# A decoder block on eight cores: weights in long runs requested after the first rows, both first tiles transposed together, feed-forward rows transposed by DMA

## The chip, the cores and the metric

The kernel runs on all 8 cores of one Trainium2 chip. Each core computes two of the sixteen sequences, alone; nothing is exchanged between cores. The metric is the time of the slowest core in microseconds (us).

## The reference

One decoder block on x (16 sequences, 2048 tokens, 1024 channels, float32). The parts that matter here:

```
h    = rmsnorm(x, norm_mix)
P    = h @ w_in                     # 1024 x 6424, cut by columns into
                                    # retention q, k, v, g; nsa q and three K/V pairs; gates; ga, gb
y_a  = silu(g) * groupnorm(retention(q, k, v)) @ w_ret_o
y_b  = nsa(...) @ w_nsa_o           # compressed, selected and window attention
x    = x + (sigmoid(ga) * y_a + sigmoid(gb) * y_b) @ w_out
h    = rmsnorm(x, norm_ffn)
a, b = split(h @ w_up)              # 1024 x 5632
x    = x + (gelu(causal_conv3(a)) * b) @ w_down
out  = rmsnorm(x, norm_final)
```

## The kernel before, in words

A core has 4096 tokens (two sequences), worked in 16 tiles of 256 tokens, each of two halves of 128. There are three passes, each a block of its own with a list of labels called `order`. All five engines walk the same list and take from it what is theirs, so the list fixes the order on each engine, and semaphores tie the engines together.

**Pass A** (`pass_a`, line 262) does the first norm, the projections of the retention, its chunks, the keys and values, and the merge gate ga. For a half tile ScalarE squares and sums the rows (label `sq`), GpSimd makes the reciprocal root, VectorE writes the normed bfloat16 rows (`xn`), TensorE transposes them in eight 128x128 blocks into a PSUM bank of its own (`tr`), and ScalarE copies them into hTA. The list begins with the four `sq`; then tile 0 is normed, transposed and projected to q and k, then tile 1 the same; then v of both tiles, then g of both. From there on tile t's retention runs with tile t+1's projections as filling. The third tile's `sq` comes first in the filling of tile 1.

Weights are float32 in DRAM and are cast to bfloat16 by loads on GpSimd's queue (`load`, line 226: load n waits until load n-8 has landed; `landed` makes an engine wait for the first so many). Six loads of 512 columns each (q, k, v0, v1, g0, g1) fill the arena AR as [128, 8, 3072], with runs of 512 elements, and stand ahead of everything on that queue; after the fourth `sq` come the keys/values (wkv), the gate (wga) and w_ret_o (wro). From tile 2 to 13 the queue copies w_up, w_down and the later passes' weights, cast, from DRAM into DRAM scratch. w_up is read there in runs of 128 elements.

SP's queue carries x, small constants and the stores: x of both first tiles, gmix and ident, then xi, zeta, dmt, gng, b1 and posf, then four pairs of small constants into KCM (4 partitions) and VCO (127 partitions, 33 bfloat16 each), then, as the list goes, the stores of hT, k, vs, vw, and x of the next tiles. TensorE and VectorE start on gmix and ident (`s_const` 32).

**Pass B** is the sparse attention and the merge; the change does not touch it.

**Pass F** (`pass_f`, line 1570) is the feed-forward part. Per tile it does 22 `up` steps (a and b products of 8 matmuls each), conv, gelu and product on ScalarE and VectorE, then four `down` products of 22 matmuls. The rows of tile t+1 are normed at steps 18 and 20 of tile t (`xn`, three buffers). Their `tr` (eight transposes on TensorE, line 1666, and ScalarE's copy, line 1703) stand between the downs of tile t: one after the first, one after the second. SP loads x1 (`sq` label) and stores the output (`fin` label). Before its walk it loads x1 of two tiles, gff, cw, cb, gfin, the up blocks 14 to 21, and w_down. Seven PSUM banks rotate among the products; the eighth holds the transposes.

Of the kernel before, what the change touches and what calls it, by code (L numbers as in the profile page):

```python
# [7 lines left out]
F32 = mybir.dt.float32  # L8
# [12 lines left out]
    0, 512, 1024, 2048, 3072, 3584, 3712, 3840, 3968, 4096, 4224, 4352, 4376, 5400)  # L21
TT = 256
# [97 lines left out]
class Prog:  # L120
# [16 lines left out]
    def build(self):  # L137
        nc = self.nc
        self.x = self.din("x", [NTOK, D])
        self.w_in = self.din("w_in", [D, N_IN])  # L140
        self.w_up = self.din("w_up", [D, 2 * DFF])
# [6 lines left out]
        self.w_ret_o = self.din("w_ret_o", [D, D])  # L148
        self.w_nsa_o = self.din("w_nsa_o", [512, D])
        self.w_out = self.din("w_out", [D, D])  # L150
        self.gng = self.din("gng", [128, 8])
        self.g_mix_row = self.din("g_mix_row", [128, D])
        self.w1 = [self.din("w1k", [2048, 256]), self.din("w1v", [2048, 256])]
        self.w2 = [self.din("w2k", [256, 64]), self.din("w2v", [256, 64])]
# [22 lines left out]
        with contextlib.ExitStack() as st, contextlib.ExitStack() as sst:  # L177
# [19 lines left out]
            self.w_c, self.n_load = 36, 53  # L197
# [6 lines left out]
            with contextlib.ExitStack() as outer:  # L204
# [9 lines left out]
                with contextlib.ExitStack() as st2, nc.psum_tensor("psbF", [128, 1024], BF16) as self.psb:  # L214
                    self.st = st2
                    self.alloc_x(3)
                    self.pass_f()
# [44 lines left out]
    def pass_a(self):  # L262
# [54 lines left out]
        for t in range(2):  # L317
            order += [("xn", t, 0), ("xn", t, 1)] + halves[t][0:6]
# [63 lines left out]
        def pe_body(eng):  # L382
# [19 lines left out]
            for lab in order:  # L402
# [10 lines left out]
                elif kind in ("q", "k"):  # L413
# [4 lines left out]
                    for dh in range(2):  # L418
                        col = (0 if kind == "q" else 512) + (2 * hh + dh) * 128
                        for kc in range(8):  # L420
                            ins = eng.matmul(bank[:, dh * TT:(dh + 1) * TT], lhsT=wr[:, kc, col:col + 128], rhs=hTs[b][:, kc, :], start=(kc == 0), stop=(kc == 7))  # L421
                    ins.then_inc(s_gen, 1)
                elif kind in ("v", "g"):
                    c, half = lab[2], lab[3]
                    col = (1024 if kind == "v" else 2048) + half * 512
# [4 lines left out]
                    for kc in range(8):  # L430
                        ins = eng.matmul(bank[:, :], lhsT=hTs[b][:, kc, cs], rhs=wr[:, kc, col:col + 512], start=(kc == 0), stop=(kc == 7))  # L431
# [8 lines left out]
                elif kind in ("ga", "ya"):  # L440
# [9 lines left out]
                    for dc in range(2):  # L450
                        col = (2 * cc + dc) * 128
                        for kc in range(8):
                            ins = eng.matmul(bank[:, dc * TT:(dc + 1) * TT], lhsT=w[:, kc, col:col + 128], rhs=rhs[:, kc, :], start=(kc == 0), stop=(kc == 7))
                    ins.then_inc(s_gen, 1)
                elif kind == "key":
# [3 lines left out]
                    for dc in range(2):  # L459
                        col = ((0, 128), (256, 512))[dd][dc]  # L460
                        for kc in range(8):
                            ins = eng.matmul(bank[:, dc * TT:(dc + 1) * TT], lhsT=wkv[:, kc, col:col + 128], rhs=hTs[b][:, kc, :], start=(kc == 0), stop=(kc == 7))
                    ins.then_inc(s_gen, 1)
                elif kind == "val":
# [4 lines left out]
                    for c0, c1, col in ((0, 128, 384), (128, 280, 640)):  # L469
                        for kc in range(8):  # L470
                            ins = eng.matmul(bank[:, c0:c1], lhsT=hTs[b][:, kc, cs], rhs=wkv[:, kc, col:col + c1 - c0], start=(kc == 0), stop=(kc == 7))
# [14 lines left out]
                elif kind == "cmp":  # L486
                    s, k = lab[2:]
                    bank = gen_bank(lab)
                    self.landed(pe, self.w_c + 4)
# [133 lines left out]
        def dve_body(eng):  # L623
# [9 lines left out]
            for lab in order:  # L633
# [3 lines left out]
                if lab == ("xn", 2, 0):  # L637
# [86 lines left out]
        def pool_body(eng):  # L724
            pool = Lane(eng, s_pool)
            pool.settle(eng.memset(mhalf[:], -0.5))
            wi = self.w_in.rearrange("(k p) n -> p k n", p=128)
            wo = self.w_ret_o.rearrange("(k p) n -> p k n", p=128)
            wu = self.w_up.rearrange("(k p) (h f c) -> k h p f c", p=128, h=2, c=128)
            us = self.wup_scr.rearrange("f p (h k c) -> k h p f c", h=2, k=8)  # L730
            for i in range(6):
                self.load(pool, i, wr[:, :, i * 512:(i + 1) * 512], wi[:, :, i * 512:(i + 1) * 512])
            for lab in order:
                kind, t = lab[0], lab[1]
                if kind == "sq":
# [19 lines left out]
                    if (t, lab[2]) == (10, 0):  # L755
                        for k in range(2):
                            for nch in range(2):
                                self.load(pool, self.w_c + 2 * k + nch, w2[k][:, nch, :], self.w2[k][nch * 128:(nch + 1) * 128, :])
                    elif (t, lab[2]) == (10, 1):
                        for k in range(2):  # L760
                            self.load(pool, self.w_c + 4 + k, self.w1_scr[k].rearrange("q (p n) -> q p n", p=16), self.w1[k].rearrange("(p q) n -> q p n", q=128))
                    elif t == 11:
# [1100 lines left out]
```

## Time and profile before

| | |
|---|---|
| three runs, us | 2517.26, 2716.65, 2815.22 (median 2716.65) |
| profiled execution, us | 2518.1 |
| its span on the slowest core, us | 2516.5 |
| TensorE busy | 2394.6 us, 95% |
| VectorE, ScalarE, GpSimd busy | 56%, 54%, 15% |
| moved by DMA | 203.47 MB, 227743 packets, 133712 of them under 512 B |

The span runs from the first to the last instruction of a core; the profiled execution's time is that plus what lies around it. The rows below are of core 1, the slowest. Engines are PE (TensorE), ACT (ScalarE), DVE (VectorE), POOL (GpSimd), SP; PEld is the weight load of TensorE. Pass A takes about the first 810 us, pass B the time to about 1555 us, pass F the rest. A transfer cast on GpSimd's queue is counted by what it writes, half of what it reads.

### The profile page before, as it was taken

Reading aid. Unit: us, or ns where it says so; the run is one execution under the profiler, and the core shown is the slowest. Engines: PE = TensorE matmul, PEld = TensorE weight load, DVE = VectorE, ACT = ScalarE, POOL = GpSimd, SP = SyncE. Lnnn points to the kernel's source line nnn. Section 1 sums busy time; section 2 is a strip of 40 time slices with the busy share of each in tenths; the row PEclk is TensorE's granted clock in tenths of the full one; section 3 lists DMA queues with packets and bytes.
Section 4 is the critical chain, followed back from the end, with each engine's and each line's share of the span. In section 5 each row is a group of like instructions: output and inputs, shape, how many; then the busy total and the mean of one; then the engine's idle time right before and its main releaser. Section 6 shows DMA issues by size and latency. Waiting matters only on the chain. (4 is left out here: it accounts for less than half of the span.)

```text
span 2516.5 us, 61379 instructions; the slowest of 8 cores (2507.9 to 2516.5 us)
## 1 busy us (share of the span) xinstructions
PE 2394.6 (95%) x21248; PEld 1765.6 (70%) x21248; DVE 1408.5 (56%) x3173; ACT 1354.9 (54%) x3180; POOL 383.2 (15%) x541
## 2 busy tenths in 40 slices
PE   5899999999998899999999996999999999999998
PEld 3577877878776566766667664777777777777776
DVE  1445545445453666576666662566666666555555
ACT  2444545445442676777777773455555555444444
POOL 2111212112011122222323231000000000000000
PEclk9999999999999899999999998999999999999999
DMA  9897896887516623333222234400111100000010
GB/s 167 128 112 104 94 117 93 104 100 105 101 50 148 190 61 85 94 88 100 61 70 77 69 94 159 145 35 35 47 56 35 35 35 35 35 35 35 35 35 35
DMA packets 227743, 203.47 MB, mean 81 GB/s; under 512 B 133712, under 2 KB 195280, under 8 KB 226416
## 3 DMA queue, kind: packets, MB, share of 16 engines
q1 hardware_dynamic: 153632, 161.66, 23.8%
q0 software_dynamic: 73808, 37.87, 15.1%
q8 instruction: 178, 2.92, 0.5%
q14 instruction: 125, 1.02, 0.2%
HBM read 180.71 MB, written 82.35 MB: 105 GB/s over the span
## 5 line engine op out<-in xcount | busy, mean ns | idle before, releaser
L1313 ACT ACTIVATE s_pe<-psf 128x512 bf16<-128x512 f32 x824 | 440.6, 604 | 149.5 <-PE psf L1236 89.0
L1686 PE MATMUL psf<-s_wdn,s_uT 128*128 128x512 bf16 x1408 | 311.4, 379 | 0.0
L1686 PEld LDWEIGHTS psf<-s_wdn,s_uT 128*128 128x128 bf16 x1408 | 136.6, 98 | 155.6
L431 PE MATMUL psf<-s_AR,s_hTA 128*128 128x512 bf16 x1024 | 233.2, 379 | 0.0
L1759 DVE SCALAR_TENSOR_TENSOR s_t<-psf,s_cw,s_t 128x256 f32<-128x256 f32 x352 | 169.5, 482 | 92.5 <-ACT s_t L1717 88.5
L1724 ACT ACTIVATE s_ge<-s_t,s_cb 128x256 f32<-128x256 f32 x352 | 178.8, 508 | 54.5 <-DVE s_t L1760 52.6
L1674 PE MATMUL psf<-s_hTF,s_AR 128*128 128x256 bf16 x1536 | 199.9, 273 | 1.2 <-ACT s_hTF L1703 1.2
L1678 PE MATMUL psf<-s_hTF,s_AR 128*128 128x256 bf16 x1536 | 199.8, 273 | 0.0
L1760 DVE SCALAR_TENSOR_TENSOR s_t<-psf,s_cw,s_t 128x256 f32<-128x256 f32 x352 | 170.3, 484 | 38.2 <-DVE s_t L1759 1.8
L1714 ACT COPY psf<-s_halo 128x2 f32<-128x2 f32 x308 | 50.2, 163 | 261.1 <-PE psf L1674 258.8
L1772 DVE TENSOR_TENSOR s_xt<-s_xt,psf 128x512 f32<-128x512 f32 x64 | 44.0, 688 | 239.2 <-PE psf L1686 239.2
L1251 PEld LDWEIGHTS bank<-s_VS,s_pe 128*128 128x128 bf16 x2176 | 127.2, 98 | 67.2 <-issue 5.5
L431 PEld LDWEIGHTS psf<-s_AR,s_hTA 128*128 128x128 bf16 x1024 | 99.4, 98 | 104.4
L1717 ACT ACTIVATE s_t<-psf,s_cw 128x256 f32<-128x256 f32 x352 | 168.8, 480 | 0.5
L1674 PEld LDWEIGHTS psf<-s_hTF,s_AR 128*128 128x128 bf16 x1536 | 150.6, 98 | 22.4 <-issue 1.5
L1678 PEld LDWEIGHTS psf<-s_hTF,s_AR 128*128 128x128 bf16 x1536 | 150.7, 98 | 17.8
L1453 POOL TENSOR_TENSOR s_ONS<-s_ONS,s_ft 128x256 f32<-128x256 f32 x128 | 96.5, 754 | 403.3 <-DVE s_ft L1412 403.1
L1251 PE MATMUL bank<-s_VS,s_pe 128*128 128x65 bf16 x2176 | 150.1, 193 | 1.9 <-DVE s_ft L1412 1.1
L1236 PE MATMUL psf<-s_QT,s_KV 100*128 100x512 bf16 (+1 forms) x412 | 148.3, 381 | 3.6 <-ACT s_pe L1313 3.1
L1767 DVE TENSOR_TENSOR s_uT<-s_ge,psf 128x256 bf16<-128x256 f32 x352 | 144.7, 411 | 7.4 <-ACT s_ge L1724 7.0
L1276 PE MATMUL psf<-s_wout,s_maTN 128*128 128x512 bf16 x512 | 126.3, 382 | 8.1 <-POOL s_maTN L1465 4.4
L421 PE MATMUL psf<-s_hTA,s_AR 128*128 128x256 bf16 x1024 | 123.0, 281 | 8.6 <-DMA s_AR<-w_in 6.8
(177 smaller groups left out, 4536.6 us busy)
## 6 DMA issues: line engine op xcount, KB each, us to landing
s_xt<-x SPq DMA_DIRECT2D x64, 512.0 KB, 7.2
x_scr<-s_xt SPq DMA_DIRECT2D x32, 512.0 KB, 4.0
s_xt<-x_scr SPq DMA_DIRECT2D x32, 512.0 KB, 5.4
out<-s_osb SPq DMA_DIRECT2D x32, 512.0 KB, 3.0
wup_scr<-w_up POOLq DMA_DIRECT2D x16, 704.0 KB, 21.8
hT_scr<-s_hTA SPq DMA_DIRECT2D x16, 512.0 KB, 19.4
ma_scr<-s_maT SPq DMA_DIRECT2D x16, 512.0 KB, 18.9
s_hTB<-hT_scr SPq DMA_DIRECT2D x32, 256.0 KB, 4.0
```

The lines of the kernel that those rows point to most:

```text
L431: ins = eng.matmul(bank[:, :], lhsT=hTs[b][:, kc, cs], rhs=wr[:, kc, col:col + 512], start=(kc == 0), stop=(kc == 7))
L1236: eng.matmul(scb[(p - 1) % 3][:, :].rearrange("p (r t) -> p r t", r=4), lhsT=KT[0:KD[g], j * 128:(j + 1) * 128], rhs=QTs[b][g][0:KD[g], :, ...
L1251: ins = eng.matmul(acc[(d - 1) % 2][:, r * 65:(r + 1) * 65], lhsT=pe_[(p - 1) % 7][:, r * 128:(r + 1) * 128], rhs=V1[:, j, g, :], start=(f ...
L1313: eng.activation(out=pe_[(p - 1) % 7][:], in_=scb[(p - 1) % 3][:, :], func=AF.Exp, scale=0.125).then_inc(s_exp, 1)
L1674: ins = eng.matmul(pa[:, 2:2 + TT], lhsT=wup[fc][:, 0, kc, :], rhs=hTs[t % 2][:, kc, :], start=(kc == 0), stop=(kc == 7))
L1678: ins = eng.matmul(pb[:, 0:TT], lhsT=wup[fc][:, 1, kc, :], rhs=hTs[t % 2][:, kc, :], start=(kc == 0), stop=(kc == 7))
L1686: ins = eng.matmul(pd[:, :], lhsT=uT[:, fc, sub * 128:(sub + 1) * 128], rhs=wdn[:, fc, half * 512:(half + 1) * 512], start=(fc == 0), stop ...
L1717: eng.activation(out=t1r[(xi[lab] - 1) % 3][:], in_=pa[:, 2:2 + TT], func=AF.Copy, scale=cw[:, fc * 3 + 2:fc * 3 + 3]).then_inc(s_t1, 1)
L1724: eng.activation(out=ger[(m - 1) % 2][:], in_=t1r[(m - 1) % 3][:], func=AF.Gelu_apprx_tanh, bias=cb[:, fc:fc + 1]).then_inc(s_ge, 1)
L1759: dve.settle(eng.scalar_tensor_tensor(out=t1[:], in0=pa[:, 1:1 + TT], scalar=cw[:, fc * 3 + 1:fc * 3 + 2], in1=t1[:], op0=ALU.mult, op1=AL ...
L1760: eng.scalar_tensor_tensor(out=t1[:], in0=pa[:, 0:TT], scalar=cw[:, fc * 3:fc * 3 + 1], in1=t1[:], op0=ALU.mult, op1=ALU.add).then_inc(s_r ...
L1767: eng.tensor_tensor(out=uT[:, fc, :], in0=ger[(m - 1) % 2][:], in1=banks[bank_of[("b", t, fc)] % 7][:, 0:TT], op=ALU.mult).then_inc(s_rd, 1)
```

## The change

- The host lays w_in, w_up, w_down, w_ret_o, w_nsa_o, w_out and the compression weights out so that each load reads one run per partition (w_in as [128, 8 x 6424], by sections; 8 x 512 elements per partition for a section of 512 columns), and the SBUF tiles take the same layout (AR as six sections; wkv in two tiles; wga and wro in two parts). w_up goes to scratch in rows of 2048 elements. There are 44 such loads for 53, as the nsa q weights and w2 need one where they needed eight and four.
- The six projection loads leave the head of GpSimd's queue: q and k are requested after the second `sq`, the other four after the fourth, both behind a wait for gmix and ident.
- At the start, both tiles are normed and transposed before the first projection: q of both, then k of both, then v and g as before.
- b1 and posf are loaded later (after the label `zt` of tile 1 on SP), and posf is cast at tile 4 instead of tile 2.
- Pass F: the label `turn` takes the place of `tr`. SP issues one DMA transpose per half tile, from xn into hTF, after waiting for xn and for the last up step of tile t-2. It stands in the list right behind `xn`, at steps 18 and 20. TensorE's transposes and ScalarE's copies are gone; `up` waits for both DMAs of its tile; the eighth bank joins the rotation. For tile 0 the two transposes stand on SP ahead of the loads of the up blocks 14 to 21 and of w_down.

The core of the diff:

```diff
+SEC = {}
+_at = 0
+for _name, _cols in (("q", 512), ("k", 512), ("v0", 512), ("v1", 512), ("g0", 512), ("g1", 512), ("kvA", 512), ("kvB", 280),
+                     ("ga0", 512), ("ga1", 512), ("nq", 512), ("gb", 1024)):
+    SEC[_name] = (_at, _cols)
+    _at += 8 * _cols
...
-        wr = self.AR[:].rearrange("p (k n) -> p k n", k=8)
-        wkv = self.sb("wkv", [128, 8, 792], BF16)
-        wga = self.sb("wga", [128, 8, D], BF16)
-        wro = self.sb("wro", [128, 8, D], BF16)
+        wr = self.AR[:].rearrange("p (i k n) -> p i k n", i=6, k=8)
+        wkv = [self.sb("wkvA", [128, 8, 512], BF16), self.sb("wkvB", [128, 8, 280], BF16)]
+        wga = self.sb("wga", [128, 2, 8, 512], BF16)
+        wro = self.sb("wro", [128, 2, 8, 512], BF16)
...
-            order += [("xn", t, 0), ("xn", t, 1)] + halves[t][0:6]
+            order += [("xn", t, 0), ("xn", t, 1)] + halves[t][0:2]
+        order += [("q", t, hh) for t in range(2) for hh in range(2)]
+        order += [("k", t, hh) for t in range(2) for hh in range(2)]
...
-                if lab == ("xn", 2, 0):
+                if lab == ("xn", 4, 0):
...
-            wi = self.w_in.rearrange("(k p) n -> p k n", p=128)
-            wo = self.w_ret_o.rearrange("(k p) n -> p k n", p=128)
-            wu = self.w_up.rearrange("(k p) (h f c) -> k h p f c", p=128, h=2, c=128)
-            us = self.wup_scr.rearrange("f p (h k c) -> k h p f c", h=2, k=8)
-            for i in range(6):
-                self.load(pool, i, wr[:, :, i * 512:(i + 1) * 512], wi[:, :, i * 512:(i + 1) * 512])
+            def section(name):
+                at, cols = SEC[name]
+                return self.w_in[:, at:at + 8 * cols]
+            us = self.wup_scr.rearrange("f p n -> (f p) n")
+            names = ("q", "k", "v0", "v1", "g0", "g1")
...
+                    if k in (1, 3):
+                        pool.wait_ge(s_const, 32)
+                        for i in (range(0, 2) if k == 1 else range(2, 6)):
+                            self.load(pool, i, self.AR[:, i * 4096:(i + 1) * 4096], section(names[i]))
                     if k == 3:
-                        for i, (c0, c1) in enumerate(((0, 512), (512, 792))):
-                            self.load(pool, 6 + i, wkv[:, :, c0:c1], wi[:, :, O_KCR + c0:O_KCR + c1])
+                        for i, name in enumerate(("kvA", "kvB")):
+                            self.load(pool, 6 + i, wkv[i][:].rearrange("p k n -> p (k n)"), section(name))
                         for i in range(2):
-                            self.load(pool, 8 + i, wga[:, :, i * 512:(i + 1) * 512], wi[:, :, O_GA + i * 512:O_GA + (i + 1) * 512])
+                            self.load(pool, 8 + i, wga[:, i, :, :].rearrange("p k n -> p (k n)"), section(("ga0", "ga1")[i]))
                         for i in range(2):
-                            self.load(pool, 10 + i, wro[:, :, i * 512:(i + 1) * 512], wo[:, :, i * 512:(i + 1) * 512])
+                            self.load(pool, 10 + i, wro[:, i, :, :].rearrange("p k n -> p (k n)"), self.w_ret_o[:, i * 4096:(i + 1) * 4096])
 
                     if 2 <= t < 10:
                         kc, h = t - 2, lab[2]
-                        self.load(pool, 12 + 3 * kc + h, us[kc, h], wu[kc, h])
+                        rows = slice((2 * kc + h) * 176, (2 * kc + h + 1) * 176)
+                        self.load(pool, 12 + 3 * kc + h, us[rows, :], self.w_up[rows, :])
...
+                elif lab == ("zt", 1, 1):
+                    for k in range(2):
+                        eng.dma_start(out=b1[k][:], in_=self.b1[k]).then_inc(s_c2, 16)
+                        eng.dma_start(out=posf[k][:], in_=self.posT[k]).then_inc(s_c2, 16)
...
+                    order.append(("turn", t + 1, (fc - 18) // 2))
...
-            order.append(("down", t, 0, 0))
-            if more:
-                order.append(("tr", t + 1, 0))
-            order.append(("down", t, 0, 1))
-            if more:
-                order.append(("tr", t + 1, 1))
-            order += [("down", t, 1, 0), ("down", t, 1, 1)]
...
-                if m >= 7:
-                    pe.wait_ge(s_rd, done[m - 7])
-                return banks[m % 7]
+                if m >= 8:
+                    pe.wait_ge(s_rd, done[m - 8])
+                return banks[m % 8]
...
-                    pe.wait_ge(s_psb, ti[("tr", t, 1)])
+                    pe.wait_ge(s_turn[t % 2], 32 * (t // 2 + 1))
...
-                        dve.wait_ge(s_tr, ti[("tr", (k - 3) // 2, (k - 3) % 2)])
+                        was = (k - 3) // 2
+                        dve.wait_ge(s_turn[was % 2], 32 * (was // 2 + 1))
...
+            def turn(t, sub):
+                k = 2 * t + sub
+                sp.wait_ge(s_xn, k + 1)
+                if t >= 2:
+                    sp.wait_ge(s_b, ui[("up", t - 2, NFC - 1)])
+                eng.dma_start_transpose(out=hTs[t % 2][:, :, sub * 128:(sub + 1) * 128], in_=xn[k % 3][:]).then_inc(s_turn[t % 2], 16)
...
+            turn(0, 0)
+            turn(0, 1)
             for fc in range(14, NFC):
                 eng.dma_start(out=wups[fc], in_=self.wup_scr[fc]).then_inc(self.s_wf[fc], 16)
-            wd = self.wdn_scr.rearrange("(f p) n -> p f n", p=128)
+            wd = self.wdn_scr.rearrange("(p f) n -> p f n", p=128)
...
+def rows_apart(w, k):
+    n = w.shape[1]
+    return np.ascontiguousarray(w.reshape(k, 128, n).transpose(1, 0, 2).reshape(128, k * n))
+def laid_w_in(w):
+    nq = w[:, O_NQ:O_NQ + 512].reshape(D, 2, 4, 64).transpose(0, 2, 1, 3).reshape(D, 512)
+    cols = [w[:, i * 512:(i + 1) * 512] for i in range(6)]
+    cols += [w[:, O_KCR:O_KCR + 512], w[:, O_KCR + 512:O_KCR + 792]]
+    cols += [w[:, O_GA:O_GA + 512], w[:, O_GA + 512:O_GA + 1024], nq, w[:, O_GB:O_GB + D]]
+    return np.concatenate([rows_apart(c, 8) for c in cols], axis=1)
...
+        "w_up": np.ascontiguousarray(inp["w_up"][0].reshape(8, 128, 2, NFC, 128).transpose(3, 1, 2, 0, 4).reshape(DFF, 2048)),
+        "w_down": rows_apart(inp["w_down"][0], NFC).reshape(DFF, D),
```

## Rows read from the trace of the kernel before

**Rows 1.** The page's first part: busy time, share of the span, instructions.

```profile
PE 2394.6 (95%) x21248; PEld 1765.6 (70%) x21248; DVE 1408.5 (56%) x3173; ACT 1354.9 (54%) x3180; POOL 383.2 (15%) x541
```

**Rows 2.** Busy time by stretch: PE, PEld, DVE, ACT, POOL; clock; DMA share; GB/s.

```profile
300.00:600.00 300.00, 299.65 (x2590) 231.76 (x2588) 149.47 (x314) 147.93 (x248) 60.06 (x80) 1.00 0.84 100
1560.00:1580.00 20.00, 7.59 (x54) 5.99 (x54) 3.91 (x5) 7.20 (x14) 1.62 (x4) 0.56 0.97 311
1614.00:1673.00 59.00, 59.00 (x464) 44.48 (x462) 35.99 (x77) 29.55 (x100) 3.16 (x8) 1.00 0.10 37
```

**Rows 3.** TensorE: who waited for whom: us, times, longest.

```profile
PE psbF L1666 <- DVE s_xn L1752: 17.6, 1, 17.6
PE psf L453 <- DMA s_wga<-w_in: 8.0, 1, 8.0
```

**Rows 4.** The chain that ended last, pass F: start us, us, what.

```profile
1568.48 1.30 DVE s_xn L1752
1574.43 1.87 PE psf L1674 x8
1614.55 4.75 PE psf L1686 x22
1619.74 4.75 PE psf L1686 x22
1624.94 9.50 PE psf L1686 x44
```

**Rows 5.** Timeline of pass F, tile 1: start us, us, instruction [idle before].

```profile
1667.20 1.28 DVE L1752 SCALAR_TENSOR_TENSOR s_xn<-s_xt,s_ss,s_gff 128x1024 bf16<-128x1024 f32 x1
1671.02 1.28 DVE L1752 SCALAR_TENSOR_TENSOR s_xn<-s_xt,s_ss,s_gff 128x1024 bf16<-128x1024 f32 x1
1672.70 4.91 PE L1686 MATMUL psf<-s_wdn,s_uT 128*128 128x512 bf16 x22
```

**Rows 6.** DMA issues: out<-in, queue, count, KB each, median us to landing.

```profile
s_hTB<-hT_scr SPq DMA_DIRECT2D x32, 256.0 KB, 4.0
s_xt<-x_scr SPq DMA_DIRECT2D x32, 512.0 KB, 5.4
k_scr<-s_kst SPq DMA_DIRECT2D x16, 256.0 KB, 13.2
s_w<-w2k POOLq DMA_DIRECT2D x2, 16.0 KB, 2.7
```

**Rows 7.** DMA queues, 120 to 123 us: packets, MB, share of 16 engines.

```profile
q0 software_dynamic: 842, 0.22, 120.6%
```

**Rows 8.** Timeline of the start of pass A.

```profile
12.40 2.48 DVE L646 SCALAR_TENSOR_TENSOR s_xn<-s_xt,s_ss,s_gmix 128x1024 bf16<-128x1024 f32 x2 [9.30 <-DMA s_ident<-ident]
23.61 0.88 POOL L229 DMA_DIRECT2D s_wga<-w_in  x1 [2.14 <-DMA s_AR<-w_in]
96.60 3.37 PE L453 MATMUL psf<-s_hTA,s_wga 128*128 128x256 bf16 x16 [8.01 <-DMA s_wga<-w_in]
```

**Rows 9.** DMA queues, 0 to 20 us, then 20 to 60 us.

```profile
q1 hardware_dynamic: 1218, 3.05, 58.1%
q0 software_dynamic: 844, 0.86, 33.3%
q0 software_dynamic: 5890, 5.94, 111.9%
q1 hardware_dynamic: 1082, 0.19, 4.7%
```

**Rows 10.** DMA queues, 140 to 150 us.

```profile
q0 software_dynamic: 252, 0.51, 35.0%
```

**Rows 11.** Timeline of SP's queue and ScalarE, start of pass A.

```profile
13.95 13.50 SPq L795 DMA_DIRECT2D s_KCM<-c_caug  x1
31.57 15.33 SPq L795 DMA_DIRECT2D s_KCM<-c_caug  x1
113.54 1.06 ACT L550 ACTIVATE s_junk<-s_xt 128x1024 bf16<-128x1024 f32 x1 [2.33 <-DMA s_xt<-x]
```

More of the change, by code:

```diff
@@ L430, in pe_body @@
                     for kc in range(8):
-                        ins = eng.matmul(bank[:, :], lhsT=hTs[b][:, kc, cs], rhs=wr[:, kc, col:col + 512], start=(kc == 0), stop=(kc == 7))
+                        ins = eng.matmul(bank[:, :], lhsT=hTs[b][:, kc, cs], rhs=wr[:, sec, kc, :], start=(kc == 0), stop=(kc == 7))
                     ins.then_inc(s_gen, 1)
@@ L450, in pe_body @@
                     for dc in range(2):
-                        col = (2 * cc + dc) * 128
+                        part, col = divmod((2 * cc + dc) * 128, 512)
                         for kc in range(8):
-                            ins = eng.matmul(bank[:, dc * TT:(dc + 1) * TT], lhsT=w[:, kc, col:col + 128], rhs=rhs[:, kc, :], start=(kc == 0), stop=(kc == 7))
+                            ins = eng.matmul(bank[:, dc * TT:(dc + 1) * TT], lhsT=w[:, part, kc, col:col + 128], rhs=rhs[:, kc, :], start=(kc == 0), stop=(kc == 7))
                     ins.then_inc(s_gen, 1)
@@ L468, in pe_body @@
                     self.landed(pe, 8)
-                    for c0, c1, col in ((0, 128, 384), (128, 280, 640)):
+                    for c0, c1, part, col in ((0, 128, 0, 384), (128, 280, 1, 128)):
                         for kc in range(8):
-                            ins = eng.matmul(bank[:, c0:c1], lhsT=hTs[b][:, kc, cs], rhs=wkv[:, kc, col:col + c1 - c0], start=(kc == 0), stop=(kc == 7))
+                            ins = eng.matmul(bank[:, c0:c1], lhsT=hTs[b][:, kc, cs], rhs=wkv[part][:, kc, col:col + c1 - c0], start=(kc == 0), stop=(kc == 7))
                     ins.then_inc(s_gen, 1)
@@ L788, in sp_body @@
                 eng.dma_start(out=dst[:], in_=src).then_inc(s_con2, 16)
-            for k in range(2):
-                eng.dma_start(out=b1[k][:], in_=self.b1[k]).then_inc(s_c2, 16)
-                eng.dma_start(out=posf[k][:], in_=self.posT[k]).then_inc(s_c2, 16)
             sp.wait_ge(s_one, 1)
@@ L1608, in pass_f @@
             order.append(("glu", t, NFC - 1))
-            order.append(("down", t, 0, 0))
-            if more:
-                order.append(("tr", t + 1, 0))
-            order.append(("down", t, 0, 1))
-            if more:
-                order.append(("tr", t + 1, 1))
-            order += [("down", t, 1, 0), ("down", t, 1, 1)]
+            order += [("down", t, sub, half) for sub in range(2) for half in range(2)]
         order += [("fsq", NTL - 1, 0), ("fsq", NTL - 1, 1), ("fin", NTL - 1, 0), ("fin", NTL - 1, 1)]
@@ L1653, in bank @@
                 m = bank_of[lab]
-                if m >= 7:
-                    pe.wait_ge(s_rd, done[m - 7])
-                return banks[m % 7]
+                if m >= 8:
+                    pe.wait_ge(s_rd, done[m - 8])
+                return banks[m % 8]
             for lab in order:
                 kind, t = lab[0], lab[1]
-                if kind == "tr":
-                    sub = lab[2]
-                    k = 2 * t + sub
-                    pe.wait_ge(s_xn, k + 1)
-                    pe.wait_ge(s_psb, ti[lab] - 1)
-                    for kc in range(8):
-                        ins = eng.transpose(out=psb[:, kc * 128:(kc + 1) * 128], in_=xn[k % 3][:, kc * 128:(kc + 1) * 128], identity=ident[:])
-                    ins.then_inc(s_tr, 1)
-                elif kind == "up":
+                if kind == "up":
                     fc = lab[2]
```

90 lines of the change are left out of this document (40 added, 50 removed).

## The prediction

> **What bounds the kernel now.** I read the page's first part, then the stages, then TensorE's waits, then the two stretches in which it stood still. TensorE is busy 95% of the span [rows 1], and in the middle of the first pass and through the feed-forward pass it is busy without a gap [rows 2]. A change can take time out of there only by taking TensorE work away. The rest of the span is holes, and the list of TensorE's waits names them [rows 3]: 17.6 us before the first feed-forward transposes and 8.0 us on the merge-gate weights (wga) are the two that the change reaches beside the very first tiles; it touches nothing between about 125 and 1555 us.
>
> **The feed-forward transposes, steady part.** In the chain, a down product runs 4.75 us, and the next starts 5.19 us after it where a set of eight transposes stands between; the two that follow without one take 9.50 [rows 4]. So a set costs 0.44 us of TensorE, and 30 sets (15 tiles after the first) 13.2 us. All of that leaves the engine which never waits. Gain 13.2 us, if the DMA transposes land in time. ScalarE's copy of each set goes too, and an eighth bank is added; both are worth nothing, because TensorE is busy 59.00 of 59.00 us there [rows 2].
>
> What hides the DMA: the two xn rows end at 1668.48 and 1672.30, the downs start at 1672.70 and run 19.0 us [rows 5], so the next tile wants both transposes by 1691.7 (the 19.0 are four products of 4.75). That is 23.2 us for the pair done one after the other, 19.4 us for the second. No DMA transpose is in this trace. From below, the nearest row is a 256 KB load in 4.0 us; from above, a 256 KB store in 512-byte runs, 13.2 us [rows 6]. A transpose writes 1,024 runs of 256 bytes; a run of that size costs 0.069 us of an engine (120.6% of 16 engines, 3 us, 842 packets) [rows 7], so 64 per engine make 4.4 us, and 2.1 us more bring it to T = 6.5 us, where 2.1 is roughly what the smallest transfer (2.7 us) spends beyond its data [rows 6]. The DMA engines are 10% busy in that stage [rows 2], which is why I stay near the lower end. At 6.5 us the pair is hidden with 10 us to spare. If the cover were gone, each microsecond beyond 23.2 for the pair would cost 15 us. SP's queue has only output stores and x1 loads behind the transposes, and both have half a tile of room; the wait on s_b is for the tile before last.
>
> The Trainium skill (VectorE: DVE Perf Modes, The three transpose paths) gives 1309 ns for one 128x128 by DMA. As an estimate by that page eight of them are 10.5 us, a pair 21; the steady gain would stand, barely, and the first tile below would lose 16.5 us in place of 5.8. No row here shows which is right.
>
> **The first feed-forward tile.** The chain there is gff's load, xn, two transposes with their copies, and the first up product at 1574.43 [rows 4]. Afterwards the first xn still ends at about 1569.8; T = 6.5 brings its rows to 1576.3, and the second, whose data follow on the same queue, ends about 4 us later, 1580.2. Loss 5.8 us. By T = 4.0 it is 0.7, by a serial pair at 13.2 it is 21.9. The loads of the last eight up blocks and of w_down are now issued behind the transposes. Together they are 9.8 MB; the DMA moved 311 GB/s there [rows 2], so they take 32 us; the first of them is due 24 us after the first up product and the downs 38 us after it, and at 311 GB/s the eight blocks are in after 13 us. They cost nothing, and if that cover went they would delay the downs of one tile only.
>
> **The start.** Now the q weights are in at 23.6 us, and TensorE waits for wga until 96.60 [rows 8]. Between 20 and 60 us the weight queue moves 5.94 MB in 5,890 packets of 1,008 bytes at 0.122 us each [rows 9]. The one stretch with longer runs (2,024 bytes) shows 0.222 us [rows 10]. A line through both gives 0.83 us for the new 8 KB run, 158 GB/s on 16 engines against 148.5 now. The new loads are requested once gmix and ident are in: ident lands last, at 12.4 [rows 8], so data flow from about 12.5. That later request costs little, because in the first 20 us x, gmix and the constants hold the engines anyway: 3.05 MB against 0.86 MB of weights [rows 9]. Then q is in at about 20, wga (10.0 MB) at 76, everything (12.1 MB) at 89. TensorE would be there: q, k, v, g of both tiles are 42 us of work behind loads that arrive every 6.6 us. Taken alone that is 96.6 - 76, a gain of up to 20.6 us. Transposing both tiles ahead of the projections puts nothing on the path: the second tile's rows are asked for before the weights and share the engines with nothing but constants.
>
> But ScalarE's square of the third tile waits for its x, which lands at 113.54, and that wait is already the last one there (2.33 us, DMA) [rows 11]. These x loads stand on SP's queue behind the small constants of VCO: 127 runs of 66 bytes on one engine. SP is held 13.5 us at the first and 15.3 us at each of the next two (two of the three rows stand) [rows 11]. 127 x 0.122 = 15.4: each small packet waits for one packet of the weight queue. With packets of 0.83 us the first alone would need 105 us, so SP is held until the weights are through, 89 us. Left are three VCO loads at 127 x 0.028 = 3.6 us each (4.7% of 16 engines, 40 us, 1,082 packets [rows 9]): 100. Then come both hT stores, b1 and posf (moved here, four issues, 2.6 us), k, vs, vw: 7 us of issue, with their packets beside it. The x load then takes 5.4 us as in a quiet stretch [rows 6]: X = 112. ScalarE and all behind it move by 112 - 113.5, so the start gains 2 us of the 20.6. Ends for this step: -20.6 if SP is not held; +30 if a lone VCO load keeps taking 15.3 us (46 us for three in place of 11, less 5 for stores that drain meanwhile). I take -2, near the price of 0.028, since it is of the same packets.
>
> Posf's use moves from tile 2 to tile 4, far off the path. The loads to scratch in tiles 2 to 13 become shorter in packets; TensorE is at 299.65 of 300 us there [rows 2], so nothing is gained. Their long packets hold up the hT and ma stores, by at most their own 2.1 MB a tile (14 us), and those stores have until the tile after next.
>
> **Sum.** -2 + 5.8 - 13.2 = -9.4. The profiled execution took 2518.1 us with a span of 2516.5, so 2509 us. The 2518.1 stands with the lowest run shown (2517.26) and 7% below the median (2716.65), which I don't forecast; the same step would move any of the runs.
>
> **Rivals.**
> A, slower than before: the DMA transposes are the bound. With a pair of 2T the total is -2 - 13.2 + (2T - 4.5) + 15 x (2T - 23.2). It is zero at T = 11.5 and +55 (2573 us) at 13.2, the upper row; it decides from 13.1. Against it: quiet engines. For it: a 256 KB store in short runs did take that. Chance 0.11; the part of T between 9 and 13 (2514 to 2560) 0.10.
> B, SP is not held behind the weights (packets are cut shorter, or the first VCO load is through before they start), and the start keeps its gain: -20.6 + 5.8 - 13.2 = -28, 2490 us. For it: SP reaches KCM some 4 us earlier, without b1 and posf ahead. Against: 13.5 to 15.3 us fit the alternation three times. Chance 0.20.
> C, the lone VCO loads stay slow: +30 + 5.8 - 13.2 = +22.6, 2541 us. Chance 0.10.
> D, the long runs bring nothing (148.5 GB/s): weights through at 94, X = 117, total -4, 2514 us; that lies in the forecast's own range, 2497 to 2520.
>
> The Trainium skill (DMA: Bandwidth & Descriptors, Queues, rings and completion order) says that an engine takes turns between queues packet by packet; by that rule the trace agrees, and it speaks against this change, as long packets starve short ones.
>
> **Numbers.** Forecast 0.45, A 0.11, upper T 0.10, B 0.20, C 0.10, and 0.04 for a gain over 2%, for which no row has the microseconds: all the best ends together are -20.6 + 0.7 - 13.2 = -33 (2485). About 2% (50 us) is what a measurement of this kernel can tell from no change. Faster by over 2%: 0.04. Slower: 0.12, A and a little of C with high T. Within: 0.84. Range 2482 to 2548: B with its best ends below, C above; A and the upper T are left out.
>
> **What would show it.** In the chain of the changed kernel, downs 4.75 us apart and up products right behind them: right; a DMA wait at each tile's first up: A. In SP's rows at the start, KCM held from about 9 to 89 us, and x of tile 2 landing near 112: right; held 15 us at a time: B. The first up product about 5.8 us later after gff than now; wga in at 76. Wrong altogether would be a change of the busy stretch between 200 and 700 us.

## The result and the profile after

The changed kernel took 2496.55 us (median of 10 runs, 2494.51 to 2903.8) beside 2518.05 us for the kernel before (median of 10, 2515.66 to 2818.61) on the same chip. The ratio is 0.9916, 95% interval 0.9903 to 0.9928: 21 us or 0.8% faster, inside the 2% that I called no difference. Some executions of every kernel here show a lower granted clock on some cores and take longer; the ratios and intervals, and the times of the experiments below, leave out those that lose over about 1.5%. Timed again later, beside other kernels, it gave 2495.0 against 2515.6 (0.9921, 0.9907 to 0.9934). The forecast was 2509 us in a range of 2482 to 2548. The time is in the range, but of the three terms of its sum only one came out.

The profiled execution has a span of 2494.5 us, where the one before had 2516.5. The page's first part, which answers [rows 1]:

```profile
PE 2374.5 (95%) x20992; PEld 1749.1 (70%) x20992; DVE 1410.8 (57%) x3173; ACT 1324.0 (53%) x3148; POOL 361.5 (14%) x532
```

TensorE has 256 instructions less (the 32 sets of eight transposes) and is busy 20.1 us less. The span fell by 22.0.

**The steady feed-forward tiles.** The chain of waits in pass F (start us, us, what), to be held against [rows 4]:

```profile
1559.55 1.30 DVE s_xn L1746
1560.91 1.36 SPq L1782
1562.38 3.21 DMA s_hTF<-s_xn
1565.72 1.87 PE psf L1673 x8
...
1606.52 18.99 PE psf L1685 x88
1625.51 0.87 PE psf L1673 x8
```

The four down products of a tile are now one piece of 18.99 us with up products right behind it; the 0.44 us gaps are gone. From the first up product to the end of the span it is 2494.5 - 1565.72 = 928.8 us, before 2516.5 - 1574.43 = 942.1: 13.3 less on the slowest core of each. In the median of the eight cores it is 942.3 and 928.7, 13.6 less.

The DMA issues of this stretch have the transposes themselves (out<-in, queue, count, median us to landing):

```profile
s_hTF<-s_xn SPq DMA_TRANSPOSE x32, 3.1
```

and the list of TensorE's waits (us, times, longest) has their only cost:

```profile
PE psf L1673 <- DMA s_hTF<-s_xn: 20.6, 1, 20.6
```

One wait in the whole pass, at the first tile, and that one is mainly for gff's load and xn ahead of it. In the chain above, SP is busy for 1.36 us with the issue of the first transpose, and the second lands 3.21 us after its own issue.

**The first feed-forward tile.** From the start of xn to the first up product it was 1574.43 - 1568.48 = 5.95 us [rows 4]; now it is 1565.72 - 1559.55 = 6.17. SP's issue and a transfer of 3.2 us took the place of two sets of transposes and two copies. In the median of the eight cores it is 5.95 and 6.12 us: 0.2 more.

**The start.** xn of the first tile of pass F began at 1568.48 and now begins at 1559.55, so 8.9 us had been won before pass F on the slowest cores; in the median of the eight it is 1563.6 and 1556.6, 7.0 us (9.1 in a second profile of the changed kernel, r_after). They come from the first 115 us. SP's queue there (start us, us, what), which answers [rows 11]:

```profile
7.77 7.98 SPq L803 DMA_DIRECT2D s_KCM<-c_caug  x1
15.79 0.62 SPq L804 DMA_DIRECT2D s_VCO<-c_ovl  x1
16.45 68.05 SPq L803 DMA_DIRECT2D s_KCM<-c_caug  x1
84.55 3.60 SPq L804 DMA_DIRECT2D s_VCO<-c_ovl  x1
88.19 3.30 SPq L803 DMA_DIRECT2D s_KCM<-c_caug  x1
91.53 0.34 SPq L804 DMA_DIRECT2D s_VCO<-c_ovl  x1
...
99.14 0.89 SPq L829 DMA_DIRECT2D s_xt<-x  x2
```

One KCM request holds SP for 68 us, to 84.6, and everything behind it waits, the x rows of tile 2 included: they are requested at 99.14. The timeline of TensorE and ScalarE there (idle time before in brackets), for [rows 8, 11]:

```profile
24.83 15.40 PE L429 MATMUL psf<-s_hTA,s_AR 128*128 128x256 bf16 x128 [4.08 <-DMA s_AR<-w_in]
79.08 1.91 PE L461 MATMUL psf<-s_hTA,s_wga 128*128 128x256 bf16 x16 [1.54 <-DMA s_wga<-w_in]
105.30 1.06 ACT L558 ACTIVATE s_junk<-s_xt 128x1024 bf16<-128x1024 f32 x1 [12.27 <-DMA s_xt<-x]
110.05 1.86 PE L470 MATMUL psf<-s_hTA,s_wkvA 128*128 128x256 bf16 x8 [9.83 <-ACT s_kst L593]
```

TensorE reaches wga at 79.08 in place of 96.60, 17.5 us earlier. Then ScalarE stands 12.3 us before the square of tile 2, for x. The casts of kst and vst come behind that square in ScalarE's order, and TensorE stands 9.8 us for a bank which one of them has to read. The last of these two rows names kst; its cause is the x of the row above it. x lands at 105.3, not 113.5 (median of the cores 104.4 and 113.0), and those 8 to 9 us are what the start keeps of its 17.5; 7.0 to 9.1 of them are left at pass F.

The DMA queues, 20 to 60 us, then 60 to 100 us (packets, MB, share of 16 engines), for [rows 9]; the second line is SP's queue, also 20 to 60 us:

```profile
q0 software_dynamic: 968, 6.75, 101.3%
q1 hardware_dynamic: 62, 0.00, 0.2%
q0 software_dynamic: 646, 4.44, 66.1%
```

While SP is held, its queue moves 62 small packets in 40 us, and 968 / 16 = 60 weight packets pass an engine in that time: one for one, on one engine. A packet of the weights now has, in the mean, 6.75 MB / 968 = 7.0 KB (110 of the 968 have 4 bytes, most of the others 8 KB) and takes 1.013 x 16 x 40 us / 968 = 0.67 us of an engine; 6.75 MB in 40 us are 169 GB/s, where it was 148.5.

### The profile page after: what moved, and what is told of

Same layout as the page of the kernel before. It is cut to its first block and busy times, and to the rows that moved or that the text cites. A ratio compares the mean times of both kernels' runs of the same rounds, so it can differ in the third digit from the quotient of the medians.

```text
span 2494.5 us, 60788 instructions; the slowest of 8 cores (2486.9 to 2494.5 us)
## 1 busy us (share of the span) xinstructions
PE 2374.5 (95%) x20992; PEld 1749.1 (70%) x20992; DVE 1410.8 (57%) x3173; ACT 1324.0 (53%) x3148; POOL 361.5 (14%) x532
## 5 line engine op out<-in xcount | busy, mean ns | idle before, releaser
L1673 PE MATMUL psf<-s_hTF,s_AR 128*128 128x256 bf16 x1536 | 200.5, 274 | 20.6 <-DMA s_hTF<-s_xn 20.6
L1207 PE MATMUL psf<-s_hTB,s_wgb 128*128 128x256 bf16 x1024 | 128.8, 272 | 0.5 <-DVE s_QT L1349 0.3
## 6 DMA issues: line engine op xcount, KB each, us to landing
wup_scr<-w_up POOLq DMA_DIRECT2D x16, 704.0 KB, 13.3
ma_scr<-s_maT SPq DMA_DIRECT2D x16, 512.0 KB, 13.3
```

Source lines behind the costliest of these rows:

```text
L1673: ins = eng.matmul(pa[:, 2:2 + TT], lhsT=wup[fc][:, 0, kc, :], rhs=hTs[t % 2][:, kc, :], start=(kc == 0), stop=(kc == 7))
```

## The experiments

The times of these kernels stand beside runs of the kernel before on the same chip, in three groups: 2515.2 us for e1 to e4, 2514.5 to 2517.0 (and three runs at 2539 to 2541, which widen the intervals) for x1, x2, e5 and e6, 2515.6 for r_after and r_xfirst. The changed kernel is in the third group only, at 2495.0; by its ratios of 0.9916 and 0.9921 it would stand at 2494 to 2495 in the others.

**e1_pad.** Is SP held because a VCO load's 127 runs don't divide and so go to one engine?

```diff
-    c["c_ovl"] = np.concatenate([np.full((127, 1), 2.0, f), ovl], axis=1).astype(bf)
+    c["c_ovl"] = np.zeros((128, 33), bf)
+    c["c_ovl"][0:127] = np.concatenate([np.full((127, 1), 2.0, f), ovl], axis=1).astype(bf)
...
-                    eng.dma_start(out=self.VCO[s][g][0:127, 64:97], in_=self.cd["c_ovl"]).then_inc(self.s_kc, 16)
+                    eng.dma_start(out=self.VCO[s][g][0:128, 64:97], in_=self.cd["c_ovl"]).then_inc(self.s_kc, 16)
```

> The changed kernel, with the constant behind VCO padded to 128 rows, so that a VCO load has 8 of its 128 short runs on each of 16 engines in place of 127 on one. Theory 1 (SP is held because the 127 runs of one engine take turns with the long weight packets): KCM and VCO are issued by about 40 us instead of 91.9, x of tile 2 is in before ScalarE wants it at 93, the wait of 12.3 us is gone, and the kernel takes 12 us less than the changed one, 2484 us. Theory 2 (the weight stream starves every short packet, the stores of hT and k too, so x stays late whatever VCO does): x still lands near 105 and the time stays 2496.

Measured: 2492.9 us, ratio 0.9914 (0.9896 to 0.9932), the changed kernel's own. SP's queue:

```profile
10.02 0.37 SPq L805 DMA_DIRECT2D s_VCO<-c_ovl  x1
17.64 5.05 SPq L833 DMA_DIRECT2D hT_scr<-s_hTA  x2
22.74 1.89 SPq L841 DMA_DIRECT2D s_b<-b1k  x1
24.67 49.85 SPq L842 DMA_DIRECT2D s_posf<-posTk  x1
...
97.57 1.43 SPq L830 DMA_DIRECT2D s_xt<-x  x2
```

The VCO loads no longer hold anything: all are out by 10.4 us. But SP is held again, for 50 us, four requests further on, and x is requested only 1.6 us earlier. And wga is used at 85.2 us (median of the cores), not at 79.0: the hT stores now run beside the weights. So the 127 runs on one engine were where the hold stood, not why x was late.

**e2_late.** The other way to the same end: the four KCM and four VCO loads moved behind the store of the merge of tile 3.

```diff
-            sp.wait_ge(s_one, 1)
-            for s in range(NSEQ):
-                for g in range(2):
-                    eng.dma_start(out=self.KCM[s][g][(96, 32)[g]:(100, 36)[g], 0:127], in_=self.cd["c_caug"]).then_inc(self.s_kc, 16)
-                    eng.dma_start(out=self.VCO[s][g][0:127, 64:97], in_=self.cd["c_ovl"]).then_inc(self.s_kc, 16)
             for lab in order:
...
                 elif kind == "ya" and lab[2] == 3:
                     eng.dma_start(out=self.mav[:, :, ts], in_=maT[:]).then_inc(s_st, 16)
+                    if t == 3:
+                        sp.wait_ge(s_one, 1)
+                        for s in range(NSEQ):
...
```

> The changed kernel, with the eight KCM and VCO loads moved on SP's queue from ahead of the tiles to behind the merge store of tile 3. Theory 1: no hold of SP at the start at all, x of tile 2 in time, 2484 us, and the VCO loads, alone there, cost 4 to 8 us of SP each and nothing on TensorE. Theory 2: x near 105 us again, 2496.

Measured: 2492.3 us, ratio 0.9910 (0.9892 to 0.9927). Its SP queue:

```profile
17.58 5.04 SPq L827 DMA_DIRECT2D hT_scr<-s_hTA  x2
22.67 43.00 SPq L835 DMA_DIRECT2D s_b<-b1k  x1
65.72 6.37 SPq L836 DMA_DIRECT2D s_posf<-posTk  x1
72.13 5.93 SPq L835 DMA_DIRECT2D s_b<-b1v  x1
78.10 5.90 SPq L836 DMA_DIRECT2D s_posf<-posTv  x1
...
95.83 0.85 SPq L824 DMA_DIRECT2D s_xt<-x  x2
```

Now b1k is held for 43 us. What lies ahead of it are two hT stores of 512 KB in 512-byte runs: 1,024 packets each, 64 on each of 16 engines. In those 43 us (22.67 to 65.67) the weight queue and SP's queue moved:

```profile
q0 software_dynamic: 903, 6.27, 96.1%
q1 hardware_dynamic: 903, 0.46, 5.1%
```

The same number from each: every short packet waits for one weight packet, as for VCO, but on all engines at once. It is 56 short packets an engine, 0.76 us each. These stores took 65.1 us to landing (median of the two), where the changed kernel, after the weights, shows 4.6. How many requests the queue takes before it holds SP I have only from these places; it was not measured by itself.

**e3_pe_tr.** The changed kernel with pass F of before, TensorE's transposes and ScalarE's copies (w_down's new layout kept).

```diff
+                    for kc in range(8):
+                        ins = eng.transpose(out=psb[:, kc * 128:(kc + 1) * 128], in_=xn[k % 3][:, kc * 128:(kc + 1) * 128], identity=ident[:])
...
+                    eng.copy(out=hTs[t % 2][:, :, sub * 128:(sub + 1) * 128], in_=psb[:].rearrange("p (k j) -> p k j", k=8)).then_inc(s_psb, 1)
...
-                eng.dma_start_transpose(out=hTs[t % 2][:, :, sub * 128:(sub + 1) * 128], in_=xn[k % 3][:]).then_inc(s_turn[t % 2], 16)
```

> The changed kernel with pass F as before (transposes on TensorE, ScalarE's copies, seven banks), the layout of w_down kept. Theory 1 (30 sets of 0.44 us off TensorE, the first tile unchanged to 0.3 us): 13.2 us more than the changed kernel, 2510 us, all of it in pass F. Rival (part of the gain of pass F comes from w_down's longer runs or the bank): less than 10 us more, 2506 or under.

Measured: 2509.8 us, ratio 0.9978 (0.9968 to 0.9989). The DMA transposes are worth 0.0062 x 2516 = 15.6 us; with the half-widths of the two intervals (2.6 and 3.1 us) taken together, 11.5 to 19.7. The chains say 13.6 - 0.2 = 13.4. The eighth bank went with them and has no run of its own. The chain of this kernel has the gap back:

```profile
1606.11 4.70 PE psf L1698 x21
1610.80 0.45 PE psbF L1678 x8
1611.25 4.32 PE psf L1698 x20
```

What is left to the start is 0.0022 x 2516 = 5.5 us (2.8 to 8.1): more than the 2 of the forecast, and in line with 7.0 from the cores' xn.

**e4_short.** The first twelve weight loads (all that the start waits for) in runs of 512 elements, as before; all else as changed.

```diff
-self.load(pool, i, self.AR[:, i * 4096:(i + 1) * 4096], section(names[i]))
+self.load(pool, i, wr[:, i, :, :], wi0[:, :, i * 512:(i + 1) * 512])
...
```

> The changed kernel with the first twelve weight loads read from the old layout, in runs of 512 elements; all other loads, the order and the time of request stay. Theory 1 (long runs bring the weights in earlier and at the same time hold SP longer): KCM is held about 15 us at a time and not once 68 us, wga is in near 93 us, x of tile 2 near 110, and the time is 5 to 8 us above the changed kernel, 2503. Rival (the start's gain comes from the order and from the later request alone): 2496, with wga in by 80 us.

Measured: 2503.8 us, ratio 0.9959 (0.9944 to 0.9975), which is 0.0043 x 2516 = 10.8 us above the changed kernel, more than the 5 to 8 expected. SP is held in short pieces again (5.46, 9.13, 16.35 us), but TensorE has a new last wait:

```profile
104.78 3.57 PE L463 MATMUL psf<-s_hTA,s_wga 128*128 128x256 bf16 x16 [11.56 <-DMA s_wga<-w_in]
```

q0 moves 6.14 MB in 20 to 60 us where the long runs move 6.75, and the later request of the weights is no longer made up: the first wga matmul comes at 97.5 us in the median of the cores, where the kernel before has 96.5 and the expectation had 93. So the long runs are needed for the start's gain: with them x is late, without them the weights are.

**x1_xfirst.** One move in the changed kernel: x of tile 2 ahead of the KCM and VCO loads.

```diff
+            for k in (4, 5):
+                sp.wait_ge(s_xn, k - 3)
+                eng.dma_start(out=xt[k % 4][:], in_=self.x[k * 128:(k + 1) * 128, :]).then_inc(s_x[k % 4], 16)
             sp.wait_ge(s_one, 1)
             for s in range(NSEQ):
...
-                if kind == "sq" and t >= 2:
+                if kind == "sq" and t >= 3:
```

> The changed kernel with one move: the x rows of tile 2 are requested on SP ahead of the KCM and VCO constants, not behind them. The hold of SP at the VCO loads stays (to about 84 us), and with it the k, vs and vw stores of tile 0, at 97 us or later, which free kst. Theory 1 (x alone): 2484 to 2486. Theory 2 (kst next): the wait of 11 us for the xn of tile 2 goes, ScalarE's wait for the kst of tile 0 grows from 10 to 15 us or more, and the time is 2490 to 2495, little under the changed kernel's 2495.

Measured: 2486.6 us. The interval of that group is wide (0.9847, 0.9771 to 0.9923), so the kernel was timed again with the changed kernel beside it.

r_after has no edit, r_xfirst the edit above.

> The changed kernel itself, unedited, timed again beside the kernel before and the run r_xfirst, for a direct comparison: 2494 to 2497, ratio 0.991 to 0.992.

> The kernel of x1_xfirst (the changed kernel with the x rows of tile 2 requested ahead of the KCM and VCO constants) timed again in more rounds. Theory 1 (the late x of tile 2 was the remaining removable wait of the start, worth some 8 us): 2486 to 2488, 0.9880 to 0.9890 of the time before, 7 to 9 us under r_after. Theory 2 (its single set of runs was a favourable one): within 3 us of r_after.

Measured: r_after 2495.0 us, 0.9921 (0.9907 to 0.9934); r_xfirst 2487.5 us, 0.9888 (0.9873 to 0.9903). The move is worth 7.5 us by the medians and 0.0033 x 2516 = 8.3 by the ratios, and the two intervals do not overlap; against the kernel before it is 28.1 us or 1.1%. ScalarE in x1_xfirst:

```profile
95.92 1.07 ACT L558 ACTIVATE s_junk<-s_xt 128x1024 bf16<-128x1024 f32 x1
97.17 1.06 ACT L558 ACTIVATE s_junk<-s_xt 128x1024 bf16<-128x1024 f32 x1
```

No wait stands before the squares, and from 60 to 130 us nothing on TensorE's list waits for kst or a DMA any more: 9.8 us gone, while the first wga matmul moved from 79.08 to 80.40. The x rows are 128 packets of 4 KB a load. In the stream of long packets the two loads took 17.3 us to landing (median), where the 512-byte stores of the same size took 65. SP is still held behind them (54.6 us at the second KCM). Theory 2's growing wait for kst did not come: that wait was x's own.

**x2_xfirst_late.** x first, and besides KCM, VCO, b1 and posf all moved behind the stores of tiles 3 and 5, so that nothing small stands in the stream.

```diff
-                elif lab == ("zt", 1, 1):
+                elif lab == ("zt", 5, 1):
                     for k in range(2):
                         eng.dma_start(out=b1[k][:], in_=self.b1[k]).then_inc(s_c2, 16)
...
-                if lab == ("xn", 4, 0):
+                if lab == ("xn", 8, 0):
                     dve.wait_ge(s_c2, 64)
```

(with the edits of e2_late and x1_xfirst)

> The changed kernel, with the x rows of tile 2 requested on SP right behind the four small constants (x needs only the first rows' buffers back), and with everything of short runs that SP requests while the long weight packets stream (KCM and VCO constants, b1, posf) moved behind the stores of tiles 3 and 5. Theory 1 (the remaining stall of the start is the x rows of tile 2, landed at 105 us, which ScalarE's square waits for 12.3 us and TensorE 11.1 us; x was late only because it is requested behind short-run transfers that the weights starve): x lands by about 30 us, the wait on the xn of tile 2 goes, and the time falls by about 9 to 11 us against the changed kernel, to 2484 to 2486 beside a changed kernel of 2495. Theory 2 (what TensorE waits for there is set by more than x: the k, vs and vw stores of tile 0, which free kst and vst, are short runs too, 6 to 10 us each while weights stream; in the changed kernel already 10.2 us of waits stand at the kst): the x wait is replaced by one on kst, and the time is 2490 to 2494.

Measured: four of its runs at 2491.46 to 2492.62 us, four at 2509 to 2510, ratio 0.9924 (0.9876 to 0.9971). By the lower four, whose median is 2492.4, it is 5 to 6 us slower than x1_xfirst, which had more small loads in the start. SP and TensorE:

```profile
18.41 9.13 SPq L830 DMA_DIRECT2D hT_scr<-s_hTA  x2
...
84.78 0.51 SPq L833 DMA_DIRECT2D k_scr<-s_kst  x1
...
86.26 3.57 PE L461 MATMUL psf<-s_hTA,s_wga 128*128 128x256 bf16 x16 [3.41 <-DMA s_wga<-w_in]
```

Neither theory had this: the wait is not kst's, the weights are later. wga is used at 86.26, not 80.40. With SP free, both hT stores go out at 18 us, into the weights. The weight queue of x1_xfirst, 20 to 60 us:

```profile
q0 software_dynamic: 870, 6.34, 94.4%
```

and of x2_xfirst_late:

```profile
q0 software_dynamic: 783, 5.68, 91.5%
```

It is 0.66 MB less of weights in 40 us, and 0.915 x 640 / 783 = 0.75 us a packet against 0.69. The start of these kernels side by side, in medians over the eight cores:

| kernel | weight queue, 20-60 us | first wga matmul | square of tile 2 | time |
|---|---|---|---|---|
| before | 5.94 MB (core 1) | 96.5 | 113.0 | 2516 |
| changed | 6.7 MB | 79.0 | 104.4 | 2495 |
| e1_pad | 6.1 MB | 85.2 | 103.4 | 2492.9 |
| e2_late | 6.0 MB | 82.6 | 102.2 | 2492.3 |
| x2_xfirst_late | 5.7 MB | 85.5 | 101.0 | 2492.4 |
| x1_xfirst | 6.3 MB | 81.3 | 96.0 | 2486.6 |

In the changed kernels the time follows the square of tile 2 (2389.5 to 2391.4 us behind it) and not wga. The same holds for e4_short (square at 112.5), e6_order (103.8) and, below, e5_head (125.7): 2390.6 to 2391.9 us. And there are two ways to lose it: x that is requested late, and stores of short runs that get into the stream and take room from the weights. The hold of SP, which I had counted as the start's whole trouble, also keeps 1 MB of stores out until the weights are in.

**e6_order.** The two first tiles in the old order, tile 0 with its six projections and then tile 1.

```diff
-            order += [("xn", t, 0), ("xn", t, 1)] + halves[t][0:2]
-        order += [("q", t, hh) for t in range(2) for hh in range(2)]
-        order += [("k", t, hh) for t in range(2) for hh in range(2)]
+            order += [("xn", t, 0), ("xn", t, 1)] + halves[t][0:6]
```

> The changed kernel with the order of before in its first two tiles: tile 0's transposes, q, k, v and g, then tile 1's. Each 1 MB section of the weights lands 6.1 to 6.4 us after the one before, and one tile uses it for about 3.4 us (8192 columns at 2.4 GHz), so TensorE waits some 2.8 us a section in tile 0, about 8 to 14 us more in all by the first wga matmul (87 instead of 79). Theory 1 (x of tile 2, landed at 105 us, sets the pace behind it, with 11 us of wait that can swallow this): within 2 us of the changed kernel, 2493 to 2497. Theory 2 (the wait for x hides less than that): 2498 to 2503.

Measured: four runs at 2492.49 to 2495.88 us, ratio 0.9876 (0.9813 to 0.9939). That interval is wide; by the runs themselves it is the changed kernel's time, as the first theory had it. TensorE waits 8.4 and 3.1 us for weights in tile 0 and reaches wga at 85.8 (median of the cores), not 79.0, and the wait for x swallows it. In this kernel the new order of the transposes brings nothing. With x early, as in x1_xfirst, it could; that pair was not run, and neither was the move of b1 and posf by itself.

**e5_head.** The long runs, requested at the head of the queue as before the change.

```diff
+            for i in range(6):
+                self.load(pool, i, self.AR[:, i * 4096:(i + 1) * 4096], section(names[i]))
...
-                    if k in (1, 3):
-                        pool.wait_ge(s_const, 32)
-                        for i in (range(0, 2) if k == 1 else range(2, 6)):
-                            self.load(pool, i, self.AR[:, i * 4096:(i + 1) * 4096], section(names[i]))
```

> The changed kernel (long runs) with the first six weight loads requested at the head of the queue, as before the change, and not once the first rows have landed. Theory 1 (long weight packets starve transfers of short runs altogether, as they held the VCO loads 68 us in the changed kernel and posf 50 us in the padded one): the identity, 256-byte runs, and gmix are held until the six sections have streamed, so the first transposes come at 40 us or later instead of 17 to 25, and the time is 2505 to 2530. Theory 2 (short runs are only slowed, in turn with the others): the weights are in 8 us earlier, the hold ends earlier, and the time is 2487 to 2495.

Measured: 2517.6 us (six runs at 2515.89 to 2520.12, two at 2536 to 2541), ratio 0.9996 (0.9948 to 1.0043): about 22 us slower than the changed kernel, as much as the whole change gained. Pass F keeps its gain here (928.4 us from its first up product to the end), so all of the loss is the start's: the first xn of pass F begins at 1578.6 us in the median of the cores, 15 us later than in the kernel before. The timeline of core 3:

```profile
21.77 2.48 DVE L654 SCALAR_TENSOR_TENSOR s_xn<-s_xt,s_ss,s_gmix 128x1024 bf16<-128x1024 f32 x2 [18.67 <-DMA s_ident<-ident]
39.32 1.01 PE L419 MATMUL psbA<-s_ident,s_xn 128*128 128x128 bf16 x8 [15.10 <-ACT s_hTA L565]
61.87 11.69 PE L429 MATMUL psf<-s_hTA,s_AR 128*128 128x256 bf16 x80 [10.60 <-DVE s_qxT L661]
```

and its DMA issues, 0 to 20 us (KB each, median us to landing):

```profile
s_ident<-ident SPq DMA_DIRECT2D x1, 32.0 KB, 19.1
...
s_gng<-gng SPq DMA_DIRECT2D x1, 4.0 KB, 54.5
```

The identity takes 19.1 us to landing in place of 7.1, and the 4 KB of gng, the last of the four constants that q's product on DVE waits for, 54.5 us. The second transposes of tile 0 wait for ScalarE, where the squares of tile 1, whose x is late too, stand ahead of the copy: 39.32 and not about 16. TensorE comes to the second part of q and k at 61.87. The identity was not held to 40 us, as Theory 1 had it, but the price is in its range. The later request is no side remark of the change but the part without which the long runs make the start slower than before.

## Why the prediction was right or wrong, point by point

- **Steady transposes, -13.2: right.** 13.6 by the median core, 13.3 by the slowest, 15.6 (11.5 to 19.7) by runs with and without them, the first tile in it.
- **T = 6.5 us for a DMA transpose: wrong by half, the term of the first tile mis-sized.** The term said +5.8; it measured +0.2. T is 3.1 us (3.1 to 4.0 over 32), below even my lower row of 4.0, and that is 3.4 of the 5.6. The rest, some 2.3, is the second transpose: I let it end about 4 us behind the first, and it ended 1.6 behind. The step that failed is the price of a 256-byte run. I took 0.069 us of an engine from a stretch in which 842 packets of about 260 bytes of the weight queue kept the engines over 100% busy. The queues at 1602 to 1612 us, a pair of transposes alone:

```profile
q1 hardware_dynamic: 2112, 0.52, 27.8%
```

That is 0.278 x 160 / 2112 = 0.021 us each. 64 of those are 1.3 us, and about 1.8 more beyond the data. A pair at 3.1 us each is far under the 23.2 us of cover, so rival A had nothing under it. (Its formula also counts the wait of 15 tiles as a gain below T = 11.6; without that the total is zero at T = 9.9 and not at 11.5.)
- **The other price for a transpose.** The Trainium skill (VectorE: DVE Perf Modes, The three transpose paths) gives 1309 ns for one 128x128 block, from which I had estimated 10.5 us for eight; the trace disagrees with that estimate: eight blocks in one instruction land in 3.1 us, 0.39 us a block, and the first tile lost 0.2 us and not 16.5. One block alone is in no run here.
- **SP is held behind the weights until they are through: right in its place and nearly in its length.** Held to 84.6, forecast 89; rival B is out. The weights came at 169 GB/s, not 158, since the line through two short packet sizes was steep: it gives 0.71 us for 7.0 KB, measured 0.67. All the same wga was in at 79.0 us and not 76, which cost nothing behind the wait for x. By the Trainium skill (DMA: Bandwidth & Descriptors, Queues, rings and completion order) engines take turns between queues packet by packet; the trace agrees, with 903 packets from either queue in the 43 us of e2_late's hold.
- **Start, -2: the term mis-sized.** It measured -7.0 in the median core (-8.9 on the slowest). The form was right (x of tile 2 sets it, not wga), but X = 112 was 105.3. The hold ended 4.4 us earlier, and behind it VCO and KCM kept SP for 7.4 us, not 11: it waited twice (3.6 and 3.3 us), not three times. Only 179 of the 508 VCO packets had moved by then, but the last ones, through by 94.0 us, held SP no more. Those two make up 8.0 us; the issues behind them (7.2 us for 7) and the x load (6.2 for 5.4) give 1.0 back.
- **Rival B, 2490 if SP is not held at VCO: its price was wrong.** I had taken the 127 runs on one engine for the one cause. In e1_pad and e2_late the VCO loads hold nothing, and the hT stores' 64 runs on every engine do the same in their place; the times are 2492.9 and 2492.3. With the measured terms of pass F the rival's price would even have been -20.6 + 0.2 - 13.6 = -34.0, 2484 us.
- **Pass F's loads behind the transposes, cost nothing: right.** The only wait in TensorE's list for pass F is the first tile's.
- **Nothing between 125 and 1555 us: right.** TensorE is busy 299.62 of 300 us from 300 to 600. From the square of tile 2 to the first xn of pass F it is 1450.6 us before (medians of the cores), 1452.2 and 1450.3 in the two profiles of the changed kernel.
- **The sum.** The measured terms, in medians over the cores, are -7.0 + 0.2 - 13.6 = -20.4, beside the -21.1 of the runs (0.0084 x 2516); the forecast had -9.4. Two errors of the same sign, 5.0 us at the start and 5.6 at the first tile, are nearly all of the difference. The time lies in the range because the range is wide, not because the sum came out.

## What to carry to other kernels

A transfer that shares the DMA engines with a stream of long packets costs about its packets per engine times the stream's packet time, so count runs, not bytes: here 512 KB loads in 4 KB rows came through in 17 us (x1_xfirst) and 512 KB stores in 512-byte runs in 65 (e2_late), medians of two each. Put what is needed soon, and has few runs, ahead of everything with many runs on the same queue, and let the many-run stores wait until the stream is over. If a wait is taken away at one place (wga, 17.5 us), ask for the load that lands next, here x by a square that stood in ScalarE's order ahead of what TensorE needed, and look where it is requested.

## What was unexpected of the hardware

- A DMA transpose of 128x1024 bf16 lands in 3.1 us (4.0 at most over 32). Its issue holds SP for 1.22 us, where each of the four x1 loads ahead of it takes 0.47.
- Packets of the weight queue take 0.67 us at a mean of 7.0 KB, and each small packet of the other queue waits for one of them (903 beside 903, 62 on one engine beside 60): a 512 KB store in 512-byte runs takes 65 us to landing in place of 4.6.
